# Hybrid encoder layer on eight cores: sample rows ahead of prompt rows, and input weights cast by GpSimd from staging buffers

### What does this kernel compute?

```python
h = rmsnorm(x, g_norm)
z = h @ w_in                                    # (S, 1024) @ (1024, 5888)
u_f, gate_f, qkv_na, gate_na, q_ca, gate_ca, g_merge = split(z)
y_f  = (fft2(u_f over positions and 96 channels).real * silu(gate_f)) @ w_f_out
y_na = (neighborhood_attention(qkv_na, rpb) * silu(gate_na)) @ w_na_out
y_ca = (memory_attention(q_ca, rmsnorm(mem) @ w_mem_kv) * silu(gate_ca)) @ w_ca_out
merged = sum over the three branches of sigmoid(g_merge_b) * y_b
x = rmsnorm(x + merged @ w_out, g_final)
# per core: x_prompt 8192 x 1024, x_sample 2 x (4096 x 1024), memory 3 x (256 x 1024)
```

### What was edited?

The samples come first in both stages: tiles 0 to 63 are the two samples, 64 to 127 the prompt. 9 units (those of the first sample) run in the spectral stage, every fifth tile from tile 76 to 116; the other 26 (9 of the second sample, 17 of the prompt) run in the main stage, at tiles 2, 5, ..., 26 and 29, 31, ..., 61. Of `Win`, 4096 columns (all but the last two gate blocks) are loaded by SyncE as f32 in 32 transfers of 128 x 1152, 128 x 896 or 128 x 1024 elements into three staging buffers, at pairs 3 to 41; GpSimd casts each two pairs later, after that pair's reciprocal root. The table of a unit signals the semaphore of its data.

```diff
-SEQS = ((0, 64), (64, 32), (96, 32))
+SEQS = ((0, 32), (32, 32), (64, 64))
+MEM_OF = (1, 2, 0)
-GATE_PAIR = (5, 14, 23, 33, 61, 63)
+GATE_PAIR = (0, 0, 0, 0, 61, 63)
+WBLOCK = [(k, 384, 0, 1152) for k in range(8)] + [(k, 1920, 1152, 896) for k in range(8)] + [(k, 2816 + c, 2048 + c, 1024) for c in (0, 1024) for k in range(8)]
+BLOCK_PAIR = {3 + (5 * b) // 4: b for b in range(32)}
-UNITS = [('p', 0, j) for j in range(17)] + [('s', b, j) for b in range(2) for j in range(9)]
+UNITS = [('s', b, j) for b in range(2) for j in range(9)] + [('p', 0, j) for j in range(17)]
-NP_U = 17
-TILE_OF = {78 + 3 * J: J for J in range(NP_U)}
+NP_U = 9
+TILE_OF = {76 + 5 * J: J for J in range(NP_U)}
-MAIN_UNIT = {3 * (J - NP_U) + 2: J for J in range(NP_U, NU)}
+MAIN_UNIT = {3 * (J - NP_U) + 2 if J < 18 else 2 * (J - 18) + 29: J for J in range(NP_U, NU)}
...
+        SG = ring('sg', [o_L + 4608 * i for i in range(3)], [128, 1152], F32)
...
+        def cast_block(pool, b):
+            k, c0, w0, n = WBLOCK[b]
+            pool.wait_ge(s_sg[b % 3], 16 * (b // 3 + 1))
+            pool.tensor_copy(out=Win[k][:, w0:w0 + n], in_=SG[b % 3][:, 0:n]).then_inc(s_win, 1)
+
+        def block_load(sp, b):
+            k, c0, w0, n = WBLOCK[b]
+            W(sp, s_win, b - 2)
+            if b == 0:
+                sp.wait_ge(s_wv, 8)
+            sp.dma_start(out=SG[b % 3][:, 0:n], in_=w_in[k * 128:(k + 1) * 128, c0:c0 + n]).then_inc(s_sg[b % 3], 16)
...
         def pool_weights(pool, v):
-            if v % 6 == 1 and v < 49:
-                k = v // 6
-                pool.dma_start(out=Win[k][:, 0:1152], in_=w_in[k * 128:(k + 1) * 128, 384:1536]).then_inc(s_win, 16)
-                pool.dma_start(out=Win[k][:, 1152:GM_OFF], in_=w_in[k * 128:(k + 1) * 128, 1920:2816]).then_inc(s_win, 16)
...
-            if v in GATE_PAIR:
+            if v - 2 in BLOCK_PAIR:
+                cast_block(pool, BLOCK_PAIR[v - 2])
+            if v in GATE_PAIR and v > 0:
                 pool_gate_weights(pool, GATE_PAIR.index(v))
...
                 if 46 <= v < 54 and v % 2 == 0:
                     f = (v - 46) // 2
-                    sp.dma_start(out=XP[f], in_=rows_of([xp, xs[0], xs[1]], f)).then_inc(m_xp[f], 16)
+                    sp.wait_ge(s_win, 32)
+                    sp.dma_start(out=XP[f], in_=rows_of(x_main, f)).then_inc(m_xp[f], 16)
+                if v in BLOCK_PAIR:
+                    block_load(sp, BLOCK_PAIR[v])
```

More of the change, by code:

```diff
@@ L161 @@
 N_PB = [[sum(len(_k1s(k)) > h for k in range(J + 1)) for J in range(len(UNITS))] for h in range(2)]
-NP_U = 17
-N_GC = [sum(1 + (len(_k1s(k)) > 1) for k in range(0 if J < NP_U else NP_U, J + 1) if J >= NP_U or k % 2 == J % 2) for J in range(len(UNITS))]
+NP_U = 9
+N_GC = [sum(2 + (len(_k1s(k)) > 1) for k in range(0 if J < NP_U else NP_U, J + 1) if J >= NP_U or k % 2 == J % 2) for J in range(len(UNITS))]
 N_YMM = [sum(_has_mirror(k) for k in range(NP_U, J)) for J in range(len(UNITS) + 1)]
-TILE_OF = {78 + 3 * J: J for J in range(NP_U)}
-TILE_OF_J = [78 + 3 * J for J in range(NP_U)]
+TILE_OF = {76 + 5 * J: J for J in range(NP_U)}
+TILE_OF_J = [76 + 5 * J for J in range(NP_U)]
 NU = len(UNITS)
-MAIN_UNIT = {3 * (J - NP_U) + 2: J for J in range(NP_U, NU)}
-SEQ_LH = ((128, 65), (64, 33), (64, 33))
-N_YB = [sum(4 if k < 64 else 8 for k in range(n + 1) if k % 2 == n % 2) for n in range(NT_ALL)]
+MAIN_UNIT = {3 * (J - NP_U) + 2 if J < 18 else 2 * (J - 18) + 29: J for J in range(NP_U, NU)}
+SEQ_LH = ((64, 33), (64, 33), (128, 65))
+N_YB = [sum(8 if k < 64 else 4 for k in range(n + 1) if k % 2 == n % 2) for n in range(NT_ALL)]
 GST = [sum(w % 3 == r for w in range(32)) for r in range(3)]
@@ L204, in build_nc @@
     xs_c = xs.rearrange("b (r c) d -> (b r) c d", c=64)
-    vd_c = {'p': vd[0:8192].rearrange("(r c) d -> r c d", c=64), 's': vd[8192:16384].rearrange("(r c) d -> r c d", c=64)}
-    x_main = [(xp, 0), (xs[0], 64), (xs[1], 96)]
-    y_main = [yp, ys[0], ys[1]]
+    vd_c = {'s': vd[0:8192].rearrange("(r c) d -> r c d", c=64), 'p': vd[8192:16384].rearrange("(r c) d -> r c d", c=64)}
+    x_main = [xs[0], xs[1], xp]
+    y_main = [ys[0], ys[1], yp]
     def rows_of(parts, g):
@@ L310, in build_nc @@
         s_wvs, s_wv, s_wfc = sem('wv_loaded'), sem('wv_scaled'), sem('wf1_cast')
-        s_rt = [sem('rt_loaded%d' % i) for i in range(2)]
-        s_wg = [sem('gate_weights_loaded%d' % i) for i in range(6)]
+        s_sg = [sem('win_staged%d' % i) for i in range(3)]
+        s_wg = [sem('gate_weights_loaded%d' % i) for i in (4, 5)]
         s_wb, s_wo = [sem('branch_weights_loaded%d' % i) for i in range(3)], sem('wo_loaded')
@@ L326, in build_nc @@
         s_ym = [sem('y_mirror_stored%d' % i) for i in range(2)]
-        s_rtm, s_gcm, s_ynm, s_ymm = sem('main_rt_loaded'), sem('main_g_loaded'), sem('main_y_natural_stored'), sem('main_y_mirror_stored')
+        s_gcm, s_ynm, s_ymm = sem('main_g_loaded'), sem('main_y_natural_stored'), sem('main_y_mirror_stored')
         t_ea, t_ed = sem('t_evicted_act'), sem('t_evicted_dve')
@@ L415, in pe_G @@
             pe.wait_ge(s_f1, 32)
-            pe.matmul(bk[5][:, 0:392], lhsT=F1['p' if a < 64 else 's'], rhs=US[a % 2], start=True, stop=True).then_inc(a_g, 1)
+            pe.matmul(bk[5][:, 0:392], lhsT=F1['s' if a < 64 else 'p'], rhs=US[a % 2], start=True, stop=True).then_inc(a_g, 1)
         def pe_Tp(pe, f):
@@ L453, in pe_unit2 @@
                 pe.wait_ge(s_gc[J % 2], 16 * N_GC[J])
-                pe.wait_ge(s_rt[J % 2], 16 * (J // 2 + 1))
                 W(pe, t_ea, T_A[J])
@@ L458, in pe_unit2 @@
                 pe.wait_ge(s_gcm, 16 * N_GC[J])
-                pe.wait_ge(s_rtm, 16 * (J - NP_U + 1))
             for kk in range(2):
@@ L539, in y_store @@
             W(en, t_ed, T_D[J + 1])
-            sq = 0 if kind == 'p' else 1 + bb
+            sq = 2 if kind == 'p' else bb
             yn, ym, syn, sym = (YN[J % 2], YM[J % 2], s_yn[J % 2], s_ym[J % 2]) if J < NP_U else (YNM, YMM, s_ynm, s_ymm)
@@ L549, in g_store @@
             c0 = 2 * (w % 32)
-            act.dma_start(out=gd['ps'[w // 32]][:, c0:c0 + 2, :], in_=GS[w % 3]).then_inc(s_gs[w % 3], 16)
+            act.dma_start(out=gd['sp'[w // 32]][:, c0:c0 + 2, :], in_=GS[w % 3]).then_inc(s_gs[w % 3], 16)
         def act_wp(act, k):
@@ L577, in v_store @@
             c0 = 2 * (w % 32)
-            act.dma_start(out=vd_c['ps'[w // 32]][:, c0:c0 + 2, :], in_=VS[w % 4].rearrange("p c h d -> p c (h d)")).then_inc(s_vs[w % 4], 16)
+            act.dma_start(out=vd_c['sp'[w // 32]][:, c0:c0 + 2, :], in_=VS[w % 4].rearrange("p c h d -> p c (h d)")).then_inc(s_vs[w % 4], 16)
         def act_d(act, u):
@@ L752, in pool_gate_weights @@
                 c0 = GM_OFF + 512 * u
-                pool.dma_start(out=Win[k][:, c0:c0 + 512], in_=w_in[k * 128:(k + 1) * 128, 768 + c0:1280 + c0]).then_inc(s_wg[u], 16)
+                pool.dma_start(out=Win[k][:, c0:c0 + 512], in_=w_in[k * 128:(k + 1) * 128, 768 + c0:1280 + c0]).then_inc(s_wg[u - 4], 16)
         def pool_rstd_x(pool, f):
@@ L792, in x_load @@
             elif w < 32:
-                src = xp_c[:, 2 * w:2 * w + 2, :]
+                src = xs_c[:, 2 * w:2 * w + 2, :]
             else:
-                src = xs_c[:, 2 * (w - 32):2 * (w - 32) + 2, :]
+                src = xp_c[:, 2 * (w - 32):2 * (w - 32) + 2, :]
             sp.dma_start(out=X2[v % 4], in_=src).then_inc(s_x[v % 4], 16)
@@ L807, in g_load @@
             n, kb = len(_k1s(J)), 64 * bb
-            g, s_g, r32, s_r = (GC[J % 2], s_gc[J % 2], RT32[J % 2], s_rt[J % 2]) if J < NP_U else (GCM, s_gcm, RT32[0], s_rtm)
+            g, s_g, r32 = (GC[J % 2], s_gc[J % 2], RT32[J % 2]) if J < NP_U else (GCM, s_gcm, RT32[0])
             if J in (0, NP_U):
@@ L815, in g_load @@
                     W(sp, t_pb[h], N_PB[h][before])
-            row = 128 * (j if kind == 'p' else NP_U + j)
-            sp.dma_start(out=r32, in_=rtd[row:row + 128, :]).then_inc(s_r, 16)
+            row = 128 * (j if kind == 'p' else 17 + j)
+            sp.dma_start(out=r32, in_=rtd[row:row + 128, :]).then_inc(s_g, 16)
             if n == 1:
@@ L888, in pe_gate @@
             W(pe, m_t, 6 * i + u - 1)
-            if i == 0:
-                pe.wait_ge(s_wg[u], 16 * 8)
+            if i == 0 and u >= 4:
+                pe.wait_ge(s_wg[u - 4], 16 * 8)
             mm8(pe, BG[u % 2], 512, HT[i % 5], GM_OFF + (u // 2) * 1024 + (u % 2) * 512).then_inc(m_g, 1)
@@ L956, in pe_main @@
         def pe_main(pe):
-            pe.wait_ge(s_win, 16 * 16)
+            pe.wait_ge(s_win, 32)
             pe.wait_ge(a_u, 128)
@@ L974, in pe_main @@
                     pe.wait_ge(m_e, CEX[i + 1])
-                    if i in (0, 64, 96):
+                    if i in (0, 32, 64):
                         pe.wait_ge(m_vm, 16 * (_seq_of(i)[0] + 1))
@@ L1040, in pe_main @@
                     pe.wait_ge(m_c, n + 1)
-                    if n in (0, 64, 96):
+                    if n in (0, 32, 64):
```

(25 more changed lines are left out.)

### Where does the old version spend its time?

The page is one execution under the profiler, slowest core; times in us unless marked ns, Lnnn a source line. Parts: engine busy times, 40 slices in busy tenths (PEclk is TensorE's granted clock), DMA queues, the critical chain, the costliest instruction groups (busy, mean ns, idle before and its releaser), DMA issues.

```text
span 4005.1 us, 103809 instructions; the slowest of 8 cores (3987.5 to 4005.1 us)
## 1 busy us (share of the span) xinstructions
PE 3909.4 (98%) x34545; PEld 2348.7 (59%) x35056; DVE 2445.8 (61%) x4461; ACT 1929.0 (48%) x3931; POOL 330.4 (8%) x602
## 2 busy tenths in 40 slices
PE   8998999999999999999999999999999999999998
PEld 5665565555655555555555555555555555555554
DVE  5555556666666666666666666666666666666665
ACT  5555544444444444444444444444444444444443
POOL 2221200000000000000000000000000000000000
PEclk9999999999999999999999999999999999999999
DMA  9999964444443544444443343343334433433432
GB/s 254 242 256 293 279 145 104 115 104 106 115 107 94 121 105 102 114 108 103 110 98 88 103 104 96 87 103 98 91 97 104 100 86 103 100 92 94 104 84 66
DMA packets 595005, 488.10 MB, mean 122 GB/s; under 512 B 458624, under 2 KB 528064, under 8 KB 585920
## 3 DMA queue, kind: packets, MB, share of 16 engines
q1 hardware_dynamic: 539968, 366.71, 38.1%
q0 software_dynamic: 31344, 82.67, 7.6%
q10 hardware_dynamic: 23184, 32.06, 2.3%
HBM read 291.90 MB, written 106.37 MB: 99 GB/s over the span
## 4 chain that ended last, share of the span: by engine, by line
PE 91%; DMA 3%; DVE 2%; ACT 2%; issue 2%; ACTq 0%; SPq 0%; DVEq 0%; POOL 0%; POOLq 0%
PE ps L876 43%; PE ps L882 11%; PE ps L939 11%; PE ps L911 10%; PE ps L408 3%; PE ps L398 3%; PE ps L1076 3%; PE ps L921 2%; DMA x<-xs 2%; DVE tr L1216 2%; ACT tr L1102 1%; PE ps L388 1%; PE ps L979 1%; PE ps L470 1%; DMA gd_p<-gs 1%
## 5 line engine op out<-in xcount | busy, mean ns | idle before, releaser
L876 PE MATMUL ps<-Win,hT 128*128 128x384 bf16 (+1 forms) x8831 | 1855.1, 355 | 16.0 <-issue 2.9
L876 PEld LDWEIGHTS ps<-Win,hT 128*128 128x128 bf16 x9216 | 860.3, 98 | 764.2 <-issue 4.1
L1216 DVE SCALAR_TENSOR_TENSOR tr<-tr,ps 128x512 f32<-128x512 f32 x512 | 352.2, 688 | 778.4 <-PE ps L911 671.9
L882 PE MATMUL ps<-hT,Win 128*128 128x128 bf16 x8192 | 521.0, 220 | 2.7 <-ACT Pn L1148 1.3
L882 PEld LDWEIGHTS ps<-hT,Win 128*128 128x128 bf16 x8192 | 481.9, 98 | 62.1 <-issue 3.1
L939 PE MATMUL ps<-Wo,mT 128*128 128x512 bf16 x2032 | 480.1, 379 | 0.0
L1102 ACT ACTIVATE tr<-ps 128x512 f32<-128x512 f32 x512 | 307.2, 600 | 146.8 <-PE ps L876 127.7
L1102 ACT ACTIVATE ta<-ps 128x512 f32<-128x512 f32 x256 | 153.1, 598 | 443.8 <-PE ps L876 288.1
L939 PEld LDWEIGHTS ps<-Wo,mT 128*128 128x128 bf16 x2032 | 198.8, 98 | 239.7
L1148 ACT ACTIVATE Pn<-ps 128x512 bf16<-128x512 f32 x512 | 260.0, 590 | 7.7 <-PE ps L921 7.7
L1216 DVE SCALAR_TENSOR_TENSOR ta<-ta,ps 128x512 f32<-128x512 f32 x256 | 174.8, 683 | 119.0 <-ACT ta L1102 118.9
(11 more groups left out here) (143 smaller groups left out, 4753.2 us busy)
## 6 DMA issues: line engine op xcount, KB each, us to landing
x<-xp SPq DMA_DIRECT2D x32, 1024.0 KB, 11.1
x<-xs SPq DMA_DIRECT2D x32, 1024.0 KB, 16.9
xl<-xp SPq DMA_DIRECT2D x64, 512.0 KB, 3.8
yp<-xl POOLq DMA_DIRECT2D x64, 512.0 KB, 3.4
xe<-xs SPq DMA_DIRECT2D x64, 512.0 KB, 3.7
xl<-xs SPq DMA_DIRECT2D x64, 512.0 KB, 3.8
ys<-xl POOLq DMA_DIRECT2D x63, 512.0 KB, 3.3
xe<-xp SPq DMA_DIRECT2D x60, 512.0 KB, 3.9
```

The costliest lines, as they stand in the source:

```text
L876: mm = pe.matmul(bk[bank][:, 0:n_], lhsT=h[:, k, :], rhs=Win[k][:, col:col + n_], start=(k == 0), stop=(k == 7))
L882: mm = pe.matmul(bk[bank][:, ch * 128:(ch + 1) * 128], lhsT=Win[k][:, col + ch * 128:col + (ch + 1) * 128], rhs=h[:, k, :], start=(k == 0) ...
L1216: dve.scalar_tensor_tensor(out=dst, in0=dst, scalar=1.0, in1=bk[BY], op0=ALU.add, op1=ALU.mult).then_inc(m_m, 1)
```

### What were the times without the change?

| | |
|---|---|
| time, median of 3 runs | 4004.49 us (4002.28 to 4009.15) |
| the profiled execution's own time | 4006.64 us |
| its span (slowest core), all cores | 4005.1 us, 3987.5 to 4005.1 us |
| TensorE busy | 3909.4 us, 98% |
| VectorE, ScalarE, GpSimd busy | 61%, 48%, 8% |
| mean granted clock per core | 0.994 to 0.996 |
| DMA moved | 488.10 MB, mean 122 GB/s |
| casting queue (software dynamic) | 82.67 MB |

### Did it help?

New time over old: 0.9976, so close to no change.

Over 12 runs of each, the kernel after takes 0.9976 of the time before (95% interval 0.9965 to 0.9987): 0.24%, or 9.6 us of 4005. In some executions of either kernel, the profiled one of the kernel after among them, the cores of one die or both ran at a lower granted clock, so ratios and ranges here are of the other executions (3993.48 to 3997.48 us for the kernel after), and the profiles are read on core 4, whose die was not affected. In a second measurement of both kernels, on another chip, the ratio was 0.9968.

What follows compares the result with a forecast made beforehand. It took the DMA engines to bound the spectral stage and TensorE the main stage. Gains of 5 us up to 300 us and 18 after made 23, say 21 with small new waits: 3983 us, range 3958 to 4012.

Steps and rivals of the forecast that it cites:

- The DMA engines limit the spectral stage.: Spectral stage before the change: DMA engines 94 to 101% busy, TensorE losing 11 us at 120 to 300 us, 34 from 300.
- Part of the loss after 300 us comes back (18 us): Spectral stage from 300 us: with half the units and no weights until pair 61, 18 of 34 lost us return.
- the units' own time leaves the stage (7 us): Eight moved units, 0.87 us of TensorE each, take 7 us out of the spectral stage and into the main stage.
- The staged route saves DMA time, "some 10 us more".: Spectral stage loads: 8.62 MB of bf16 took the casting queue 67.5 us; as 17.2 MB of f32, 57 us.
- Up to 300 us the stage stays nearly full and gains 5 us.: Pairs 3 to 41: 6.1 us of DMA against 6.5 of TensorE per pair, so only 5 of 11 lost us return.
- no weights until pair 61: Spectral stage from 300 us: no weight loads expected before pair 61, part of the reason for 18 us coming back.
- The units cost the main stage 7 us.: Main stage, bound by TensorE: the eight moved units add 7 us there, at 0.87 us each.
- The named way to the other side: GpSimd's waits for staged blocks delay TensorE 1 to 1.5 us at 32 blocks: 40 us lost, 4022 us; slower 0.11.

### Why was the prediction wrong: it had the sign and missed half the size?

The forecast was 3983 us, 21 us less; measured were 9.6 us less. The change is two changes, and they pull against each other. With the new order and nine units in the spectral stage alone, weights loaded as before, the kernel took 0.9947 of the time before, 21 us less. With the staged weights alone it took 1.0030, 12 us more. The staged weights take back about half of what the moved units bring; that is the main cause of the outcome. The 21 us of the forecast were booked for both changes together. That the new order and units alone brought just that number is luck: the forecast also counted on a gain up to 300 us, and there they stood at 75.8 tiles at 300 us, on another chip, against 76.5 in the kernel before.

- **The DMA engines limit the spectral stage.** Right from 300 us on: from 300 to 500 us they were 100% busy before on core 4, and removing eight units' traffic there raised TensorE from 1432 to 1507 matmuls while its own units' matmuls fell by about half.
- **Part of the loss after 300 us comes back (18 us) and the units' own time leaves the stage (7 us).** Right in size. From 300 us to the main stage took 229.9 us before and 212.3 us after (median of four cores), with 2.4 more tiles done in it, 8 us of work: 25.6 us better, 25 forecast.
- **The staged route saves DMA time, "some 10 us more".** Too large. On core 4 the two loading queues took 56.4% and 26.2% of 260 us with the casting queue, and 77.1% and 3.8% with staging at the same number of tiles: 4 us less. But on core 7 of the same two runs, with as many bytes, they took 4 us more. Per MB of source, with the casting queue's bytes counted twice, the mean of cores 4 to 7 is 3.49 us with casting transfers and 3.51 us with staging. Only in the two kernels compared, before and after, is it lower with staging: 3.42 and 3.32 us, some 6 us of 205. These are the rows of core 4 (window 40 to 300 us; new order and nine units with casting transfers, then staged with each block cast three pairs after its load):

```profile
q1 hardware_dynamic: 8064, 43.42, 56.4%
q0 software_dynamic: 7520, 8.62, 26.2%
```

```profile
q1 hardware_dynamic: 12127, 58.01, 77.1%
q0 software_dynamic: 1184, 1.28, 3.8%
```

- **Up to 300 us the stage stays nearly full and gains 5 us.** This step failed, and it is the one that counts. At 300 us the changed kernel was 2.4 tiles, 8 us, behind: 13 us between the forecast and the trace, against 11.4 us between the whole forecast and the time. The step compared a mean of 6.1 us of DMA with 6.5 us of TensorE per pair over pairs 3 to 41, and so put the cost of the staged weights at nothing.
  - The stage did not stay full. From 120 to 300 us the DMA engines of cores 4 to 7 were busy 0.88 to 0.92 of the time, after 0.94 to 0.97 in the kernel before, while GpSimd and with it VectorE waited for staged blocks. Of the 2.4 tiles, 1.7 were already missing at 260 us. So these tiles were not lost to the six blocks from pair 35 on, the first of which was issued at 259.2 to 265.5 us on these cores. The wait for the casts is the likely cause, and not shown for this kernel alone: on another chip, with each block cast one pair later, the stage was 2.3 tiles further on at 300 us.
  - Being behind at 300 us is not by itself the loss, as that run began its main stage only 0.8 us earlier. The end of the stage moved with the place of the blocks' bytes. The units' reads begin at pair 35 and the tables (four of the six loads of the bias table, 0.46 MB each) at pair 38, so six of the 32 blocks, 3 MB, are loaded together with them, just ahead of the stretch from 300 us on in which the DMA engines were full already before the change. The forecast had "no weights until pair 61" there; the last block was issued at 308.9 us and cast at 332.1 us. With one block at every pair, done by pair 34, and each cast three pairs after its load, the staged kernel ran as fast as without staging: main stage from 505.7 us against 506.2 us, four of five runs 3986.98 to 3989.6 us against 3989.51 to 3990.8 us, though its fifth run of 4022.49 us leaves the ratio's interval wide. With the same blocks up to pair 41, issued by GpSimd, the main stage started at 514.9 us, and the DMA engines were busy 0.93 of the time from 60 to 225 us in place of 1.00. The difference of 9 us in time rests on four runs against six, 3986.98 to 3989.6 us and 3995.51 to 4002.06 us.
- **The units cost the main stage 7 us.** Nearly: 8.4 us, 1.05 us per unit and not 0.87.
- **The named way to the other side: GpSimd waits for blocks and holds up TensorE at each of 32.** The mechanism is real, the price was not. In the changed kernel VectorE waited for a root 7 times, 21 us on core 4. With the cast one pair sooner it waited 24 times, 53 us, and the time rose to 1.0033. With the cast one pair later than in the change these waits vanished, yet the median fell by 2.3 us only, within the spread, and ScalarE waited 23 us longer for rows on core 4 and 26 us on the mean of all eight: the same lateness showed at another engine.

The Trainium skill, "DMA: Bandwidth & Descriptors", Rules for kernel authors, says that spreading transfers over the issuing engines does not help bandwidth, as all run on the same 16 DMA engines. The runs agree: with the blocks issued by GpSimd in place of SyncE the kernel took 0.9966 of the time before, against 0.9961 and 0.9968 in two measurements with SyncE.

The same table of the Trainium skill advises to issue a DMA early and to wait on its semaphore late. The runs agree where the slack was below the 9.5 us (median) that a block took to land: with one pair of slack, 6.5 us, in place of two the kernel took about 23 us more. They also show the limit of it: a third pair of slack gave 2.3 us.

Still open: the casting transfers also had some 2 MB of f32 left at pairs 37 and 43, against 3 MB in the blocks from pair 35, and the kernel with them began its main stage as early (506.2 us) as the one with every block done by pair 34. Whether the single megabyte or the coincidence with the tables at pairs 38 to 41 makes the difference was not tried. Nor was one block at every pair with three buffers and the cast two pairs later. The new order and the smaller number of units were never run apart, so the 21 us belong to both together.

### What carries over to other kernels?

Where DMA limits a stage, set the bytes of each short stretch against the engines' rate there; a mean over the whole stage hides the stretch that is already over it, and the time that the DMA engines idle ahead of it. Moving 3 MB into the earlier pairs, where the engines had been busy 0.93 of the time, brought the next stage forward by 9 us here. A wait that vanishes from one engine is a gain only if the end of the stage moves: look at when the next stage starts. And test the halves of a combined change apart, since half of the gain of one may be paying for the other.

### What did the runs show of the hardware?

- Transfers that cast f32 to bf16 took about as much DMA-engine time per MB of source as plain f32 transfers: for both loading queues, 40 to 300 us, 3.49 us per MB with casting transfers and 3.51 with staging (cores 4 to 7 of one chip), 3.45 and 3.46 (eight cores of another, blocks at every pair).
- GpSimd casts 128 x 1024 elements from f32 to bf16 in 1.05 to 1.10 us on average (core 4 of two executions of the changed kernel), little beside the 9.5 us (6.3 to 23.0) that a staged block took from issue to landing.
- With all 16 DMA engines busy core 4 moved 295 to 297 GB/s in these windows, for rows, units and blocks alike, and the eight cores 294 to 313 GB/s from 300 to 350 us; with the casting queue's bytes counted as bf16 a window as full (60 to 120 us before the change) shows 257 GB/s.
